# Recurrence of a gated linear attention: the next head's gate projection between scores and updates, running sums ahead of the chain of states

## The chip, the cores and the metric

The kernel runs on one core of one Trainium2 chip. The metric is device time in microseconds (us) of one execution, the median of several runs. The engines are named as the profile names them: PE is TensorE (matrix products), PEld its weight loads, DVE is VectorE, ACT is ScalarE, POOL is GpSimd, SP is SyncE, which only issues transfers here.

## What is computed

The program is two transformer blocks for one sequence of 512 tokens and a width of 1024, all in float32. The first block holds a gated linear recurrence with 8 heads of 128 keys and 128 values, a sparse attention, and a mixture of 32 experts; the second holds a forgetting attention, pooling, and a second mixture of experts. The change lies in the recurrence alone:

```python
def _hgrn2(q, f_raw, v, lb):
    ...
    f = lb + (1 - lb) * jax.nn.sigmoid(f_raw)
    log_f = jnp.log(f)
    k = 1 - f
    ...
    b = jnp.cumsum(lfc, axis=3)
    b_last = b[:, :, :, -1:, :]
    q_in = qc * jnp.exp(b)
    k_in = kc * jnp.exp(-b)
    k_end = kc * jnp.exp(b_last - b)
    att = jnp.einsum('nbhid,nbhjd->nbhij', q_in, k_in)
    att = jnp.where(causal, att, 0)
    o_intra = jnp.einsum('nbhij,nbhje->nbhie', att, vc)
    upd = jnp.einsum('nbhcd,nbhce->nbhde', k_end, vc)
    decay = jnp.exp(b_last[:, :, :, 0, :])
    def step(S, xs):
        q_n, dec_n, u_n = xs
        o_n = jnp.einsum('bhcd,bhde->bhce', q_n, S)
        S = dec_n[..., None] * S + u_n
        return S, o_n
```

A chunk has 32 tokens, so there are 16. The inputs q, f_raw, v and a gate g are projections of the same normalised activations by 128 columns of weights for each head. The gate's sigmoid is multiplied to the output in a later stage.

## The kernel before

Everything is written out by hand in `recurrence`: each engine has its own program, and semaphores named in a table `S` order them. A wait stands in an engine's program where it is written, and what is behind it on that engine waits too. The stage works head after head, 8 heads, as a software pipeline: while head n goes through its scores, updates, chain of states and outputs, the projections of head n+1 are made.

**PE.** `project_qf(n+1)` makes the q and f projections of the next head (8 products of 128x512 each, into the banks `proj[0]` and `proj[1]`, L615). `scores_and_updates(n)` transposes the decayed keys `k_end` into `tr_out` (L643), makes the scores (L648), then waits for the keys that ACT copies out of `tr_out` (`ktok_kept`) and makes 16 updates of the state, one for each chunk, in four banks `upd` (L658). `project_gv(n+1)` makes the next head's gate projection g (L615, into `proj[0]`) and value projection v (32 products of 128x128, L634, into `proj[1]`). `outputs(n)` waits for the masked scores (`att_ready`) and for the whole chain of states (`chain_done`) and sums the inner part (L665) and the part from the states (L670) in `tr_out`. In a loop over the heads this is: `project_qf(n+1)`, `scores_and_updates(n)`, `project_gv(n+1)`, `outputs(n)`.

**ACT.** In the loop: `keep_qf(n+1)` copies q (L697) and takes the sigmoid of f (L699); `keep_keys(n)` copies the transposed keys (L707); `keep_gate(n+1)` takes the sigmoid of the gate projection (L703); `log_decay(n+1)` takes the logarithm of the forget gate (L711); `decays(n+1)` waits for the running sums and for `chain_done` of head n, and takes three exponentials (L720, L721, L723); `keep_outputs(n)` copies the outputs and their squares (L728, L729). Sigmoid, logarithm and exponential each have a table load ahead of them in every head.

**DVE.** In the loop: `forget(n+1)` (L755, L758), `masked_scores(n)` (L772, L774), `chain(n)`, `running(n+1)`, `keep_values(n+1)` (L792, waits for `outputs_done` of head n, as `v_tok` is still read until then), `decayed(n+1)` (L797, L799) and `rest.multiply(n+1)`, a batch of a matrix-vector product that has nothing to do with the recurrence (L206). `chain(n)` is a copy (L779) and 14 steps that each need the one before, with a drain between them (L783). `running(n+1)` waits for the logarithm and makes a scan (L762) and a difference (L765).

**POOL** multiplies the keys to `k_end` (L827), and issues the loads of the batches for `rest.multiply`. **SP** loads the next head's four slices of weights, each when the projection that used the old one is done, in the order q, f, g, v.

Of the kernel before, what the change touches and what calls it, by code (L numbers as in the profile page):

```python
# [18 lines left out]
HEADS = 8  # L19
# [535 lines left out]
def recurrence(k, gate, squares, first_slices, rest, send_next):  # L555
# [13 lines left out]
    with ExitStack() as ctx:  # L569
# [26 lines left out]
        with nc.Block() as block:  # L596
            @block.sync
            def _(sp):
                opening.sync(sp, first_slices.send)
                with sp.Fori(1, HEADS) as n:  # L600
                    for s, a in enumerate(slices):
                        sp.wait_ge(S["used_" + a], n)
                        sp.dma_start(w[s], w_hg[n, s]).then_inc(S["loaded_" + a], 16)
                send_next(sp)

            @block.tensor
            def _(pe):
                opening.tensor(pe)

                def feature_major(s, a, bank, n, first=False):  # L610
                    pe.wait_ge(S["loaded_" + a], n * 16 + 16)
                    for kc in range(KC):
                        if first:
                            pe.wait_ge(opening.kept, kc + 1)
                        last = pe.matmul(proj[bank][:, :], w[s][:, kc, :], k.hT[:, kc, :],  # L615
                                         start=(kc == 0), stop=(kc == KC - 1))
                    last.then_inc(S["used_" + a], 1)

                def project_qf(n, first):
                    if not first:  # L620
                        pe.wait_ge(S["g_kept"], n)
                    feature_major(0, "q", 0, n, first)
                    if not first:
                        pe.wait_ge(S["v_kept"], n)
                    feature_major(1, "f", 1, n)

                def project_gv(n):
                    pe.wait_ge(S["q_kept"], n + 1)
                    feature_major(2, "g", 0, n)
                    pe.wait_ge(S["f_kept"], n + 1)  # L630
                    pe.wait_ge(S["loaded_v"], n * 16 + 16)
                    for c in range(TC):
                        for kc in range(KC):
                            last = pe.matmul(proj[1][:, c * P:(c + 1) * P], k.hT[:, kc, c * P:(c + 1) * P],  # L634
                                             w[3][:, kc, :], start=(kc == 0), stop=(kc == KC - 1))
                    last.then_inc(S["used_v"], 1)

                def scores_and_updates(n, first):
                    pe.wait_ge(S["kend_ready"], n + 1)
                    if not first:  # L640
                        pe.wait_ge(S["raw_kept"], n)
                    for c in range(TC):
                        last = pe.transpose(tr_out[:, c * P:(c + 1) * P], k_end[:, c * P:(c + 1) * P], k.const("ident"))  # L643
                    last.then_inc(S["keys_turned"], 1)
                    pe.wait_ge(S["qin_ready"], n + 1)
                    pe.wait_ge(S["kin_ready"], n + 1)
                    for c in range(TC):
                        last = pe.matmul(score[:, c * P:(c + 1) * P], k_in[:, c * P:(c + 1) * P],  # L648
                                         q_in[:, c * P:(c + 1) * P], start=True, stop=True)
                    last.then_inc(S["scores_done"], 1)  # L650
                    pe.wait_ge(S["ktok_kept"], n + 1)
                    pe.wait_ge(S["v_kept"], n + 1)
                    if not first:
                        pe.wait_ge(S["chain_done"], n)
                    for c in range(TC):
                        for r in range(QC):
                            rows = slice(r * HG_CHUNK, (r + 1) * HG_CHUNK)
                            last = pe.matmul(upd[r][:, c * P:(c + 1) * P], k_tok[rows, c, :], v_tok[rows, c, :], start=True, stop=True)  # L658
                    last.then_inc(S["updates_done"], 1)

                def outputs(n):
                    pe.wait_ge(S["att_ready"], n + 1)
                    pe.wait_ge(S["chain_done"], n + 1)
                    for c in range(TC):
                        last = pe.matmul(tr_out[:, c * P:(c + 1) * P], att[:, c, :], v_tok[:, c, :],  # L665
                                         start=True, stop=False, skip_group_check=True)
                        for r in range(QC):
                            ch = c * QC + r
                            if ch:
                                last = pe.matmul(tr_out[r * HG_CHUNK:(r + 1) * HG_CHUNK, c * P:(c + 1) * P],  # L670
                                                 q_in[:, ch * HG_CHUNK:(ch + 1) * HG_CHUNK], state[:, ch, :],
                                                 start=False, stop=True, skip_group_check=True)
                    last.then_inc(S["outputs_done"], 1)

                project_qf(0, True)
                project_gv(0)
                project_qf(1, False)
                scores_and_updates(0, True)
                project_gv(1)
                outputs(0)  # L680
                with pe.Fori(1, HEADS - 1) as n:
                    project_qf(n + 1, False)
                    scores_and_updates(n, False)
                    project_gv(n + 1)
                    outputs(n)
                scores_and_updates(HEADS - 1, False)
                outputs(HEADS - 1)

            @block.scalar
# [57 lines left out]
            def _(dve):  # L747
# [12 lines left out]
                def running(n):  # L760
                    dve.wait_ge(S["logf_ready"], n + 1)
                    dve.tensor_tensor_scan(b, k.const("chunk_cont"), logf, 0.0, ALU.mult, ALU.add).then_inc(S["b_ready"], 1)  # L762
                    dve.wait_ge(S["b_ready"], n + 1)
                    b_v = b.rearrange("p (n j) -> p n j", j=HG_CHUNK)
                    dve.tensor_tensor(left.rearrange("p (n j) -> p n j", j=HG_CHUNK),  # L765
                                      b_v[:, :, HG_CHUNK - 1:HG_CHUNK].broadcast_to([P, N_CHUNK, HG_CHUNK]), b_v,
                                      ALU.subtract).then_inc(S["left_ready"], 1)

                def masked_scores(n):

                    dve.wait_ge(S["scores_done"], n + 1)
                    dve.tensor_scalar(att.rearrange("p c i -> p (c i)"), score[:, :], 3e38, -3e38, ALU.min, ALU.max)  # L772
                    dve.drain()
                    dve.tensor_tensor(att, att,  # L774
                                      k.const("hg_causal").unsqueeze(1).broadcast_to([P, TC, P]), ALU.mult).then_inc(S["att_ready"], 1)

                def chain(n):
                    dve.wait_ge(S["updates_done"], n + 1)
                    dve.tensor_copy(state[:, 1, :], upd[0][:, 0:P])  # L779
                    for ch in range(1, N_CHUNK - 1):  # L780
                        dve.drain()
                        end = (ch + 1) * HG_CHUNK - 1
                        last = dve.scalar_tensor_tensor(out=state[:, ch + 1, :], in0=state[:, ch, :], scalar=eb[:, end:end + 1],  # L783
                                                        in1=upd[ch % QC][:, (ch // QC) * P:(ch // QC + 1) * P],
                                                        op0=ALU.mult, op1=ALU.add)
                    last.then_inc(S["chain_done"], 1)
# [8 lines left out]
                def decayed(n, first):  # L795
                    dve.wait_ge(S["eb_ready"], n + 1)
                    dve.tensor_tensor(q_in[:], q, eb, ALU.mult).then_inc(S["qin_ready"], 1)  # L797
                    dve.wait_ge(S["enb_ready"], n + 1)
                    dve.tensor_tensor(k_in[:], key, enb, ALU.mult).then_inc(S["kin_ready"], 1)  # L799
# [9 lines left out]
                with dve.Fori(0, HEADS - 1) as n:  # L809
                    forget(n + 1, False)  # L810
                    masked_scores(n)
                    chain(n)
                    running(n + 1)
                    keep_values(n + 1, False)
                    decayed(n + 1, False)
                    rest.multiply(dve, n + 1)
# [1626 lines left out]
```

## Time and profile before

| | us |
|---|---|
| median of 3 runs | 2218.34 |
| lowest and highest | 2217.14, 2220.13 |
| the profiled execution | 2220.23 |
| its span, first to last instruction | 2218.4 |
| the recurrence's first projection to its last output (L615 to L729) | 36.7 to 332.6 |
| one head in the loop | 34.84 |

The profile is of one execution. Its page gives the busy time of each engine, the span in 40 slices, the DMA queues and the costliest groups of instructions. The timeline lists instructions in order of time, like ones merged; the number in square brackets is the idle time of the engine before the row, and what ended it. A row on PE has a matmul's end modelled, so rows that follow without a wait overlap a little. "PEclk" is the granted clock of TensorE as a share of full speed, 2.4 GHz; its other level is 0.50, 1.2 GHz.

### The profile page before, as it was taken

To read this page: it belongs to the slowest core of one execution; us is meant where nothing else is said; L and a number is where in the kernel's file an instruction comes from. 1 tells how busy PE (TensorE), PEld (TensorE's weight loads), DVE (VectorE), ACT (ScalarE), POOL (GpSimd) and SP (SyncE) were. 2 spreads that over 40 slices of the span, in tenths; PEclk is the share of its full clock that TensorE was granted. 3 is DMA by queue.
4 is the path that set the end of the run, shared out by engine and by line. 5 is a ranking of instruction groups with operands and counts; after the bars stand their busy time and mean duration, and the time that the engine had idled before them with its cause. 6 is when DMAs were issued, how large, how long until landed. Compare 5 with 4: busy or idle time off the path is not lost. (4 is left out here: it accounts for less than half of the span.)

```text
span 2218.4 us, 20746 instructions
## 1 busy us (share of the span) xinstructions
PE 1760.1 (79%) x7276; PEld 883.5 (40%) x7276; DVE 614.7 (28%) x1582; ACT 441.0 (20%) x1034; POOL 85.4 (4%) x100
## 2 busy tenths in 40 slices
PE   5999979889999999546777877773699984777881
PEld 2655644456654444242232333321444634222320
DVE  5444445635530001430000000004314513000005
ACT  3332322034430000011111111111101501222221
POOL 1100000000000000000000000002000000000001
PEclk8999989999999999857999999996699995899895
DMA  8533327711207222435999999993221005699993
GB/s 352 179 137 134 112 105 292 284 61 42 76 29 205 97 76 86 177 142 227 427 427 427 428 427 427 427 428 122 77 73 59 27 21 243 264 425 425 425 383 124
DMA packets 67891, 493.46 MB, mean 222 GB/s; under 512 B 7816, under 2 KB 9032, under 8 KB 42481
## 3 DMA queue, kind: packets, MB, share of 16 engines
q1 hardware_dynamic: 51808, 404.37, 44.9%
q0 software_dynamic: 11408, 71.48, 9.0%
q10 hardware_dynamic: 4608, 16.78, 1.9%
q8 instruction: 36, 0.59, 0.1%
q14 instruction: 31, 0.25, 0.0%
HBM read 456.84 MB, written 39.88 MB: 224 GB/s over the span
## 5 line engine op out<-in xcount | busy, mean ns | idle before, releaser
L1852 PE MATMUL moe_up_ps<-moe_wu,moe_hg 128*64 128x512 f32 x1536 | 385.3, 660 | 119.4 <-DMA moe_wu<-in_exp_gate 43.3
L1852 PEld LDWEIGHTS moe_up_ps<-moe_wu,moe_hg 128*64 128x64 f32 x1536 | 135.1, 151 | 368.1 <-issue 361.4
L1869 PE MATMUL moe_res_ps<-moe_wd,moe_midT 128*64 128x512 f32 x768 | 176.9, 611 | 35.2 <-DMA moe_wd<-in_exp_down 19.9
L1913 DVE TENSOR_TENSOR moe_sig<-moe_sig,moe_up_ps 128x512 f32<-128x512 f32 (+1 forms) x32 | 17.7, 554 | 578.0 <-ACT moe_sig L1893 578.0
L615 PE MATMUL hg_proj<-hT,hg_w 128*128 128x512 f32 x384 | 170.9, 602 | 6.5 <-DMA hg_w<-in_w_hg 6.5
L1882 ACT ACTIVATE moe_hg<-moe_x_ps,mod,scale_ffn 128x128 f32<-128x128 f32 x256 | 92.7, 468 | 231.9 <-PE moe_x_ps L1836 231.9
L1869 PEld LDWEIGHTS moe_res_ps<-moe_wd,moe_midT 128*64 128x64 f32 x768 | 59.9, 139 | 131.7 <-issue 109.1
L1462 PE MATMUL mg_ps<-hT,xn 128*128 128x512 f32 x256 | 111.2, 592 | 1.1 <-PEq L1188 1.1
L615 PEld LDWEIGHTS hg_proj<-hT,hg_w 128*128 128x128 f32 x384 | 72.6, 192 | 95.0 <-issue 86.7
L2114 PE MATMUL p_ps<-hT,p_w 128*128 128x512 f32 x192 | 86.1, 611 | 1.1 <-PEq L486 1.1
L1893 ACT ACTIVATE moe_sig<-moe_up_ps 128x512 f32<-128x512 f32 (+1 forms) x32 | 15.7, 491 | 292.9 <-PE moe_up_ps L1852 292.9
L1462 PEld LDWEIGHTS mg_ps<-hT,xn 128*128 128x128 f32 x256 | 48.6, 190 | 62.6 <-issue 62.6
L1836 PE MATMUL moe_x_ps<-consts,hT 128*128 128x128 f32 x256 | 36.7, 289 | 44.5 <-DMA hT<-sent 44.5
L1488 DVE TENSOR_TENSOR mg_part<-mg_sig,mg_ps 128x512 f32<-128x512 f32 x16 | 11.0, 687 | 203.9 <-PE mg_ps L1462 203.9
L1900 ACT ACTIVATE moe_res<-moe_res_ps 128x512 f32<-128x512 f32 x64 | 34.7, 594 | 162.5 <-PE moe_res_ps L1869 162.5
L1216 PE MATMUL at_proj<-hT,at_wq_w 128*128 128x512 f32 x128 | 61.4, 607 | 0.9 <-PEq L1047 0.9
L964 PE MATMUL kv_ps<-hT,kv_w 128*128 128x512 f32 x128 | 58.9, 616 | 2.5 <-PEq L596 2.1
L215 DVE CUSTOM_DVE_ANT_0 rest_w<-rest_w,onT 128x1024 f32<-128x1024 f32 x48 | 56.2, 1220 | 16.2 <-DMA rest_w<-in_mod_rest 15.7
L634 PEld LDWEIGHTS hg_proj<-hg_w,hT 128*128 128x128 f32 x512 | 58.4, 192 | 3.8 <-issue 3.8
L1919 DVE TENSOR_TENSOR moe_mid<-moe_sig,moe_up_ps 128x512 f32<-128x512 f32 (+1 forms) x32 | 17.7, 554 | 149.3 <-PE moe_up_ps L1852 147.1
L634 PE MATMUL hg_proj<-hg_w,hT 128*128 128x128 f32 x512 | 58.5, 275 | 0.0
L2114 PEld LDWEIGHTS p_ps<-hT,p_w 128*128 128x128 f32 x192 | 37.6, 197 | 48.3 <-issue 48.3
(338 smaller groups left out, 2151.1 us busy)
## 6 DMA issues: line engine op xcount, KB each, us to landing
moe_wu<-in_exp_up SPq DMA_DIRECT2D x32, 2048.0 KB, 28.7
moe_wu<-in_exp_gate SPq DMA_DIRECT2D x32, 2048.0 KB, 19.2
moe_wd<-in_exp_down SPq DMA_DIRECT2D x32, 2048.0 KB, 20.7
moe_wu<-in_exp_in SPq DMA_DIRECT2D x32, 2048.0 KB, 19.7
moe_wd<-in_exp_down SPq DMA_DIRECT2D x32, 1024.0 KB, 13.4
rest_w<-in_mod_rest POOLq DMA_DIRECT2D x16, 1536.0 KB, 7.9
hg_w<-in_w_hg SPq DMA_DIRECT2D x32, 512.0 KB, 3.9
rest_w<-in_mod_rest POOLq DMA_DIRECT2D x8, 2048.0 KB, 9.1
```

What stands on the lines that cost most here:

```text
L215: dve.tensor_tensor_reduce(self.w[:, s, :], self.w[:, s, :], self.acts[:, 1, :], 1.0, 0.0, ALU.mult, ALU.add, self.k.mod_raw[:, at:at + 1])
L615: last = pe.matmul(proj[bank][:, :], w[s][:, kc, :], k.hT[:, kc, :], start=(kc == 0), stop=(kc == KC - 1))
L634: last = pe.matmul(proj[1][:, c * P:(c + 1) * P], k.hT[:, kc, c * P:(c + 1) * P], w[3][:, kc, :], start=(kc == 0), stop=(kc == KC - 1))
L964: last = pe.matmul(ps[s][:, :], w[s][:, kc, :], k.hT[:, kc, :], start=(kc == 0), stop=(kc == KC - 1))
L1216: last = pe.matmul(proj[:, :], wq[s][:, kc, :], k.hT[:, kc, :], start=(kc == 0), stop=(kc == KC - 1))
L1462: last = pe.matmul(ps[s][:, :], w[s][:, kc, :], sources[s][:, kc, :], start=(kc == 0), stop=(kc == KC - 1))
L1836: last = pe.transpose(x_ps[kc // 4][:, kc % 4 * P:(kc % 4 + 1) * P], xg[:, kc * P:(kc + 1) * P], k.const("ident"))
L1852: last = pe.matmul(up_ps[u][e * SLOTS:(e + 1) * SLOTS, :], hg[:, kc, e * SLOTS:(e + 1) * SLOTS], wu[u][b % u_sets[u]][e][:, kc, :], start= ...
L1869: last = pe.matmul(res_ps[side][e * SLOTS:(e + 1) * SLOTS, :], midT[:, f, e * SLOTS:(e + 1) * SLOTS], wd[b % d_sets][e][:, f, side * 512:( ...
L1882: last = act.activation(hg[:, kc, :], x_ps[kc // 4][:, kc % 4 * P:(kc % 4 + 1) * P], ACT.Identity, scale=scale[:, kc:kc + 1], bias=shift[: ...
L1900: last = act.activation(res[:, side * 512:(side + 1) * 512], res_ps[side][:, :], ACT.Copy)
L2114: last = pe.matmul(ps[s][:, :], w[s][:, kc, :], k.hT[:, kc, :], start=(kc == 0), stop=(kc == KC - 1))
```

## The change

`project_gv` is split into `project_g` and `project_v`, `scores_and_updates` into `scores` and `updates`. PE's order in a head becomes: q and f of the next head, scores, g of the next head, updates, v of the next head, outputs. On DVE the running sums of the next head stand ahead of the chain of states. No instruction is added or removed.

```diff
@@ -624,9 +624,11 @@
                         pe.wait_ge(S["v_kept"], n)
                     feature_major(1, "f", 1, n)
 
-                def project_gv(n):
+                def project_g(n):
                     pe.wait_ge(S["q_kept"], n + 1)
                     feature_major(2, "g", 0, n)
+
+                def project_v(n):
                     pe.wait_ge(S["f_kept"], n + 1)
                     pe.wait_ge(S["loaded_v"], n * 16 + 16)
                     for c in range(TC):
@@ -635,7 +637,7 @@
                                              w[3][:, kc, :], start=(kc == 0), stop=(kc == KC - 1))
                     last.then_inc(S["used_v"], 1)
 
-                def scores_and_updates(n, first):
+                def scores(n, first):
                     pe.wait_ge(S["kend_ready"], n + 1)
                     if not first:
                         pe.wait_ge(S["raw_kept"], n)
@@ -648,6 +650,8 @@
                         last = pe.matmul(score[:, c * P:(c + 1) * P], k_in[:, c * P:(c + 1) * P],
                                          q_in[:, c * P:(c + 1) * P], start=True, stop=True)
                     last.then_inc(S["scores_done"], 1)
+
+                def updates(n, first):
                     pe.wait_ge(S["ktok_kept"], n + 1)
                     pe.wait_ge(S["v_kept"], n + 1)
                     if not first:
@@ -673,17 +677,23 @@
                     last.then_inc(S["outputs_done"], 1)
 
                 project_qf(0, True)
-                project_gv(0)
+                project_g(0)
+                project_v(0)
                 project_qf(1, False)
-                scores_and_updates(0, True)
-                project_gv(1)
+                scores(0, True)
+                project_g(1)
+                updates(0, True)
+                project_v(1)
                 outputs(0)
                 with pe.Fori(1, HEADS - 1) as n:
                     project_qf(n + 1, False)
-                    scores_and_updates(n, False)
-                    project_gv(n + 1)
+                    scores(n, False)
+                    project_g(n + 1)
+                    updates(n, False)
+                    project_v(n + 1)
                     outputs(n)
-                scores_and_updates(HEADS - 1, False)
+                scores(HEADS - 1, False)
+                updates(HEADS - 1, False)
                 outputs(HEADS - 1)
 
             @block.scalar
@@ -809,8 +819,8 @@
                 with dve.Fori(0, HEADS - 1) as n:
                     forget(n + 1, False)
                     masked_scores(n)
+                    running(n + 1)
                     chain(n)
-                    running(n + 1)
                     keep_values(n + 1, False)
                     decayed(n + 1, False)
                     rest.multiply(dve, n + 1)
```

## Rows read from the trace of the kernel before

**Rows 1.** The page: PE's busy time; 40 slices of PE and of its granted clock.

```profile
PE 1760.1 (79%) x7276; PEld 883.5 (40%) x7276; DVE 614.7 (28%) x1582; ACT 441.0 (20%) x1034; POOL 85.4 (4%) x100
...
PE   5999979889999999546777877773699984777881
...
PEclk8999989999999999857999999996699995899895
```

**Rows 2.** Waits of PE, 45 to 335 us: who waited for whom, total, times, longest.

```profile
PE hg_tr_out L665 <- DVE hg_area L783: 10.5, 1, 10.5
PE hg_upd L658 <- ACT hg_area L707: 9.1, 7, 1.3
```

**Rows 3.** Windows of one head each, first and last of six: busy by engine, clock, DMA.

```profile
80.49:115.34 34.85, 33.54 (x195) 20.42 (x194) 15.88 (x33) 10.43 (x20) 1.85 (x2) 1.00 0.55 198
...
254.71:289.55 34.84, 33.54 (x196) 20.42 (x195) 15.87 (x33) 10.32 (x20) 1.85 (x2) 1.00 0.39 140
```

**Rows 4.** Timeline, PE and its weight loads in head 0: start, us, what.

```profile
80.93 1.06 PE L648 MATMUL hg_score<-hg_q_in,hg_k_in 128*128 128x128 f32 x8
83.30 1.17 PE L658 MATMUL hg_upd<-hg_area 32*128 32x128 f32 x32 [1.31 <-ACT hg_area L707]
84.40 7.13 PE L615 MATMUL hg_proj<-hT,hg_w 128*128 128x512 f32 x16
91.37 7.31 PE L634 MATMUL hg_proj<-hg_w,hT 128*128 128x128 f32 x64
...
98.41 0.30 PEld L665 LDWEIGHTS hg_tr_out<-hg_area 128*128 128x128 f32 x2
...
101.50 14.00 PE L615 MATMUL hg_proj<-hT,hg_w 128*128 128x512 f32 x32
```

**Rows 5.** Timeline, ACT in the same head.

```profile
82.07 0.69 ACT L699 ACTIVATE hg_area<-hg_proj,cols 128x512 f32<-128x512 f32 x1
82.65 0.59 ACT L707 ACTIVATE hg_area<-hg_tr_out 128x512 f32<-128x512 f32 x1
91.71 0.69 ACT L703 ACTIVATE ohT<-hg_proj,cols 128x512 f32 x1 [8.46 <-PE hg_proj L615]
92.41 1.28 ACT L711 ACT_TABLE_LOAD   x1
93.70 0.63 ACT L711 ACTIVATE hg_area<-hg_area 128x512 f32<-128x512 f32 x1
```

**Rows 6.** Timeline, DVE in the same head.

```profile
84.79 0.69 DVE L774 TENSOR_TENSOR hg_area<-hg_area,consts 128x512 f32<-128x512 f32 x1
85.40 0.28 DVE L779 COPY hg_area<-hg_upd 128x128 f32<-128x128 f32 x1
85.78 5.82 DVE L783 SCALAR_TENSOR_TENSOR hg_area<-hg_area,hg_upd 128x128 f32<-128x128 f32 x14
94.36 1.23 DVE L762 TENSOR_TENSOR_SCAN hg_area<-consts,hg_area 128x512 f32<-128x512 f32 x1 [2.77 <-ACT hg_area L711]
95.62 0.69 DVE L765 TENSOR_TENSOR hg_area<-hg_area 128x512 f32<-128x512 f32 x1
101.83 0.69 DVE L792 TENSOR_TENSOR hg_area<-hg_proj,value_bias 128x512 f32<-128x512 f32 x1 [5.51 <-PE hg_tr_out L670]
```

**Rows 7.** Timeline, end of the last head: DVE's chain and PE's first weight load behind it.

```profile
319.68 5.82 DVE L783 SCALAR_TENSOR_TENSOR hg_area<-hg_area,hg_upd 128x128 f32<-128x128 f32 x14
325.62 0.50 PEld L665 LDWEIGHTS hg_tr_out<-hg_area 128*128 128x128 f32 x2 [10.64 <-issue]
```

**Rows 8.** Windows: outputs of head 0 and of head 7; two stretches behind idle time.

```profile
98.41:101.50 3.09, 3.09 (x41) 1.82 (x39) 0.00 (x0) 0.00 (x0) 0.25 (x1) 1.00 0.49 164
325.65:330.94 5.29, 5.29 (x38) 2.79 (x38) 0.00 (x0) 0.00 (x0) 0.00 (x0) 0.50 0.22 94
...
1259.89:1263.09 3.20, 3.20 (x8) 1.09 (x10) 0.00 (x0) 0.00 (x0) 0.00 (x0) 0.50 0.99 420
1282.13:1285.33 3.20, 3.20 (x16) 1.40 (x18) 0.00 (x0) 0.00 (x0) 0.00 (x0) 1.00 1.01 430
```

**Rows 9.** Timeline, PE: the idle time ahead of those two stretches, in square brackets.

```profile
1259.89 8.70 PE L1852 MATMUL moe_up_ps<-moe_wu,moe_hg 128*64 128x512 f32 x32 [2.57 <-issue]
...
1282.13 4.08 PE L1869 MATMUL moe_res_ps<-moe_wd,moe_midT 128*64 128x512 f32 x18 [2.63 <-DMA moe_wd<-in_exp_down]
```

**Rows 10.** Windows: PE without a pause on products of 24 columns (L985).

```profile
432.02:437.10 5.08, 5.08 (x48) 5.08 (x46) 4.30 (x8) 0.00 (x0) 0.00 (x0) 1.00 0.40 167
437.20:441.00 3.80, 3.80 (x19) 3.70 (x18) 3.22 (x8) 0.00 (x0) 0.00 (x0) 0.50 0.00 0
```

## The prediction

> **What bounds the kernel now.** I read the page first: PE is busy for 79% of the span, and in the slices that hold the recurrence (36.7 to 332.6 us, slices 1 to 6) it stands at 9 in the four that hold nothing else, the clock at 9 [rows 1]. So in this stage only what PE does, or waits for, counts. I then read the stage head by head: 34.84 us a head, the same from the first to the sixth within 0.01 us, PE busy 33.54 of them, clock 1.00, DVE busy 15.88, ACT 10.4 [rows 3]. The 1.30 us left over are one wait. The list of PE's waits shows it: seven times 1.3 us, 9.1 us in all, PE ahead of the updates (L658), released by ACT's copy of the turned keys (L707); besides it there is only the 10.5 us at the end of the last head, where nothing is left to project [rows 2].
>
> The timeline of one head says why. Scores end at 80.93 + 1.06 = 81.99; the key copy stands on ACT behind the sigmoid of f and runs from 82.65 to 83.24, and the updates start at 83.30 [rows 4, 5]. Then PE runs without a hole: updates 1.10, g 6.97, v 7.04 (91.37 to the outputs' first weight load at 98.41), outputs 3.09, and q and f of the next head but one [rows 4]. The chain of states is done at 85.78 + 5.82 = 91.60, 6.8 us before the outputs need it: it is hidden under g and v [rows 4, 6]. That slack is what the change spends.
>
> **The change, part by part.**
>
> *Gate projection ahead of the updates.* Nothing is added, all 8 products of g keep their cost of 6.97 us. g needs q copied (done long before) and its weights (loaded a head earlier), so it starts where PE now falls idle. It overlaps the scores' end as it now overlaps the updates' end, by 83.30 + 1.17 - 84.40 = 0.07: start 81.99 - 0.07 = 81.92 [rows 4]. The updates then start at 81.92 + 6.97 = 88.89, when the keys (83.24) are long there: the wait of 1.30 us is gone. v starts at 89.99 and is done at 97.03, so PE could begin the outputs 98.41 - 97.03 = 1.38 us earlier than now. Taken alone that is 7 x 1.38 = 9.7 us gained. SP's load of the next g slice goes out 2.5 us earlier, in the same place in its queue; POOL's queue is not touched, and its products with the keys come from the exponentials, which PE needs 12 us later.
>
> *Running sums ahead of the chain.* This is the part with the price. DVE's program is in order: the chain of head n, free to start at about 90.0 when the updates are done, now stands behind the scan of head n+1, and that waits for the logarithm, which stands on ACT behind the gate's sigmoid. I take the distances from the rows as they are. From g's first product to the sigmoid is 91.71 - 84.40 = 7.31, so the sigmoid starts at 81.92 + 7.31 = 89.23. From there the table load of 1.28, the logarithm and the start of the scan take 94.36 - 91.71 = 2.65: the scan starts at 91.88 [rows 4 to 6]. Scan and difference last until 95.62 + 0.69 = 96.31, that is 1.95: 93.83. The chain starts 0.08 before the end of what stands before it (84.79 + 0.69 = 85.48 against 85.40) and takes 91.60 - 85.40 = 6.20: it is done at 93.83 - 0.08 + 6.20 = 99.95 [rows 6]. Behind a chain that ends last PE's first weight load comes 325.62 - 325.50 = 0.12 later [rows 7]: the outputs start at 100.07, and not at 98.41. So PE waits 100.07 - 97.03 = 3.0 us ahead of the outputs in place of 1.30 ahead of the updates, and each head is **1.66 us longer**, 7 heads 11.6 us. Heads 0 to 6 have this order; head 7 has no next head, and its tail stays as it is.
>
> Who else waits behind the late chain? ACT's exponentials of the next head now wait for it until 99.95 instead of 95.64, and end at about 101.7 (103.0 if their table load waits too). What they feed, the key product on POOL, q_in and k_in on DVE, is needed at the next transposes, some 14 us later. The value copy (L792) waits for the outputs now as then [rows 6]. ACT's copy of the outputs (L728) has them at 103.2, and is free by then. None of this is last.
>
> *The clock.* PE's wait gets from 1.3 to 3.0 us, and behind it come the outputs, narrow products of 32 columns of weights. At 1.30 us the clock stayed at 1.00 in every head [rows 3]. No row shows this stage with a wait of 3 us, so I bound it. Lower end: nothing. The 2.63 us of idle time ahead of 1282.13 left the next 3.2 us at 1.00 [rows 8, 9]. Upper end: the 2.57 us ahead of 1259.89 were followed by 3.2 us at 0.50, which costs half of them, 1.6; and the outputs of the last head, at 0.50, took 5.29 us against 3.09, which is 2.2 more [rows 8, 9]; both together 3.8 a head. Of 21 such pauses of 2.5 to 3.0 us between 415 and 2120 us that began at the high clock, 12 were followed by a fall and 9 not; two of them stand in the rows. Here I expect the fall in nearly every head, since outputs do little to hold the clock: 5 us of products of 24 columns without any pause ended at 0.50 too [rows 10], and the 5.29 us of the last head's outputs did not bring it back [rows 8]. I take 2.0 a head, near to the outputs' own 2.2, since they are what stands behind the pause: 7 x 2.0 = **14.0 us**.
>
> The Trainium skill speaks here too ("TensorE: Matmul & The Clock Gate", section "Why this matters for your kernels"): it advises against idle gaps of more than about 3 us between bursts of products. By that rule a pause of 3.0 us sits on the edge, the fall may stay out, and the time is that of the second rival below. The rows with 2.57 us of idle time and a fall behind it speak against it.
>
> *Sum.* 11.6 + 14.0 = 25.6 us longer. The profiled execution took 2220.2 with a span of 2218.4; it lies 1.9 above the median of 2218.3. From the profile 2220.2 + 25.6 = 2245.8, from the median 2243.9. The stages after the recurrence are the same and only start later. Forecast: **2244 us**.
>
> **The rivals.**
>
> *Faster: the chain fits under v.* If the chain were done before v's end at 97.03, only the removed wait would count: 2218.3 - 9.7 = 2208.6. The place is the sequence from the end of g to the end of the chain, sigmoid to last state, 99.95 - 89.23 = 10.7 us; it has to shrink by 2.9. From 1.3 us shorter on, the sign turns. For it: the updates lie ready on DVE for longer than now. Against it: each piece is a row of one engine with its own duration, and the 14 steps are bound to each other, 5.82 us in heads 0 and 7 alike [rows 6, 7]. 3%.
>
> *The late chain alone, the clock holds:* 2218.3 + 11.6 = 2229.9. For it: 9 of the 21 pauses. Against it: what stands behind the pause here. 14%.
>
> *The clock stays low into the next q as well*, the upper bound: 7 x (1.66 + 3.8) = 38 us, 2256. For it: the last head's outputs left it at 0.50. Against it: 14 us of full products follow in every head, and such work has run at 1.00 in all six heads [rows 3]. 6%.
>
> *It does less than it says*: the two waits trade one for one, as when the scan did not wait for the gate (an earlier logarithm by 1.7 us), 2218, within 0.2%. ACT's order is not touched by the diff, so there is no reason for it. 3%.
>
> **How the numbers follow.** Forecast 74%, rivals 3, 14, 6 and 3%. A measurement of this kernel tells about 0.2%, 4.4 us, from no change. Slower by more holds the forecast and the second and third rival, 94%; within 3%; faster 3%. The range reaches from the second rival, less 1 us for the spread of the runs, to a forecast with 1 us more a head: 2229 to 2251.
>
> **What would show it.** In the profile after, PE's wait ahead of L658 is gone, and a wait of about 3 us stands ahead of the outputs (L665), released by DVE's chain (L783), seven times. The chain starts right behind the difference (L765). A head lasts 36.5 us if the clock holds and about 38.5 if it falls, and windows over the outputs then show 0.50. I am wrong if the outputs wait for nothing, if the scan starts before the gate's sigmoid, or if heads stay at 34.8 us.

## The result, and the profile after

The changed kernel took 2247.82 us, median of 4 runs (2247.35 to 2255.01), against 2219.24 of the kernel before beside it. The ratio is 1.0132, 95% interval 1.0104 to 1.0160: 28.6 us slower, forecast 25.6. The profiled execution has a span of 2245.6 against 2218.4, 27.2 more.

The line numbers are those of the changed kernel, up to ten higher than before: L645 transposes, L650 scores, L662 updates, L636 v, L669 and L674 outputs; on ACT L713 the gate's sigmoid, L721 the logarithm, L730 the exponentials; on DVE L772 and L775 the running sums, L789 and L793 the chain.

The list of PE's waits in the recurrence, 45 to 365 us of the changed kernel (who waited for whom: us in total, times, longest), answers to [rows 2]:

```profile
PE hg_tr_out L669 <- DVE hg_area L793: 26.4, 8, 8.3
PE kv_ps L974 <- PEq L596: 2.1, 1, 2.1
PE hg_tr_out L645 <- ACT xn L739: 1.9, 1, 1.9
```

The seven waits ahead of the updates are gone from it. (PEq is PE's sequencer, and its row is the start of the next stage. The 1.9 us ahead of the last head's transposes stood in the list of before as well.) In their place PE waits eight times for DVE's chain (L793) ahead of the outputs (L669): 8.3 us in the last head, as before a little over 10, and 26.4 - 8.3 = 18.1 us in seven heads, 2.6 each.

Head 0 on the timeline (start, us, what), PE, ACT and DVE, answers to [rows 4 to 6]:

```profile
80.96 1.06 PE L650 MATMUL hg_score<-hg_q_in,hg_k_in 128*128 128x128 f32 x8
81.86 7.03 PE L615 MATMUL hg_proj<-hT,hg_w 128*128 128x512 f32 x16
88.82 1.17 PE L662 MATMUL hg_upd<-hg_area 32*128 32x128 f32 x32
89.92 7.41 PE L636 MATMUL hg_proj<-hg_w,hT 128*128 128x128 f32 x64
99.95 0.46 PE L669 MATMUL hg_tr_out<-hg_area 128*128 128x128 f32 x2 [2.62 <-DVE hg_area L793]
...
103.01 14.00 PE L615 MATMUL hg_proj<-hT,hg_w 128*128 128x512 f32 x32
```

```profile
89.06 0.69 ACT L713 ACTIVATE ohT<-hg_proj,cols 128x512 f32 x1 [5.79 <-PE hg_proj L615]
89.77 1.28 ACT L721 ACT_TABLE_LOAD   x1
91.06 0.63 ACT L721 ACTIVATE hg_area<-hg_area 128x512 f32<-128x512 f32 x1
99.87 1.28 ACT L730 ACT_TABLE_LOAD   x1 [8.18 <-issue]
```

```profile
84.83 0.69 DVE L784 TENSOR_TENSOR hg_area<-hg_area,consts 128x512 f32<-128x512 f32 x1
91.72 1.23 DVE L772 TENSOR_TENSOR_SCAN hg_area<-consts,hg_area 128x512 f32<-128x512 f32 x1 [6.20 <-ACT hg_area L721]
92.98 0.69 DVE L775 TENSOR_TENSOR hg_area<-hg_area 128x512 f32<-128x512 f32 x1
93.59 0.28 DVE L789 COPY hg_area<-hg_upd 128x128 f32<-128x128 f32 x1
93.97 5.83 DVE L793 SCALAR_TENSOR_TENSOR hg_area<-hg_area,hg_upd 128x128 f32<-128x128 f32 x14
```

Read it from the bottom: DVE has nothing to do for 6.20 us while it waits for the logarithm, though the updates that the chain needs are through at 88.82 + 1.17 = 89.99. So the chain starts at 93.59, 3.6 us after it could, ends at 99.80, and PE, whose values were done at 89.92 + 7.41 = 97.33, starts the outputs at 99.95.

Windows of one head each (from transposes to transposes, the edge at 156.00 being 0.14 us early; busy time of PE, PEld, DVE, ACT, POOL, then the granted clock), the first two of six, and windows over the outputs of heads 0 and 1, answer to [rows 3] and [rows 8]; then the q and f products behind the outputs of head 1, and the transposes of head 7, in the changed kernel and in that of before:

```profile
80.53:116.85 36.32, 33.70 (x196) 20.34 (x195) 16.00 (x33) 10.44 (x20) 1.86 (x2) 1.00 0.52 190
116.85:156.00 39.15, 36.56 (x195) 21.60 (x194) 15.88 (x33) 10.33 (x20) 1.85 (x2) 0.91 0.30 109
...
99.83:102.92 3.09, 2.97 (x38) 1.81 (x38) 0.00 (x0) 2.95 (x4) 0.00 (x1) 1.00 0.09 37
136.10:140.20 4.10, 3.96 (x30) 2.27 (x30) 0.00 (x0) 2.95 (x4) 0.99 (x1) 0.57 0.05 20
```

```profile
141.11 15.19 PE L615 MATMUL hg_proj<-hT,hg_w 128*128 128x512 f32 x32
...
335.78 1.09 PE L645 MATMUL hg_tr_out<-consts,hg_k_end 128*128 128x128 f32 x4 [1.93 <-ACT xn L739]
```

```profile
312.55 0.63 PE L643 MATMUL hg_tr_out<-consts,hg_k_end 128*128 128x128 f32 x4 [1.93 <-ACT xn L729]
```

In head 0 the outputs come at the high clock, and the head is 36.32 us long, 1.48 more than the 34.84 of before: that is the late chain alone. In head 1 the outputs run at 0.57, mostly at the low level, the 32 products of q and f behind them take 15.19 us where they took 14.00 behind head 0, and the head has 39.29 (116.85 to the next transposes at 156.14). Over heads 0 to 6 the transposes of head 7 come 335.78 - 312.55 = 23.2 us later than before. The rest of the 27.2 us arises behind the recurrence, in the next stage. One piece of it is a wait for weights, which the same stage had before as 0.40 us, and the other is the 16 products behind that wait, 8.83 us against 7.13; first the row of the changed kernel, then that of before:

```profile
375.36 8.83 PE L974 MATMUL kv_ps<-hT,kv_w 128*128 128x512 f32 x16 [2.29 <-DMA kv_w<-in_w_kv]
```

```profile
349.94 7.13 PE L964 MATMUL kv_ps<-hT,kv_w 128*128 128x512 f32 x16 [0.40 <-DMA kv_w<-in_w_kv]
```

By the end of these products the changed kernel is 384.19 - 357.07 = 27.1 us behind, which is all of it. The granted clock in them is 0.80 (375.36 to 384.02) against 1.00 (349.94 to 356.91).

### The profile page after: what moved, and what is told of

Read it like the earlier page. It is cut to its first block and busy times, and to the rows that moved or that the text cites. A ratio compares the mean times of both kernels' runs of the same rounds, so it can differ in the third digit from the quotient of the medians.

```text
span 2245.6 us, 20746 instructions
## 1 busy us (share of the span) xinstructions
PE 1780.8 (79%) x7276; PEld 890.2 (40%) x7276; DVE 615.2 (27%) x1582; ACT 441.5 (20%) x1034; POOL 85.5 (4%) x100
## 5 line engine op out<-in xcount | busy, mean ns | idle before, releaser
L615 PE MATMUL hg_proj<-hT,hg_w 128*128 128x512 f32 x384 | 175.7, 616 | 6.5 <-DMA hg_w<-in_w_hg 6.5
L636 PE MATMUL hg_proj<-hg_w,hT 128*128 128x128 f32 x512 | 59.2, 276 | 0.0
L636 PEld LDWEIGHTS hg_proj<-hg_w,hT 128*128 128x128 f32 x512 | 57.9, 192 | 1.3 <-issue 0.5
## 6 DMA issues: line engine op xcount, KB each, us to landing
moe_wu<-in_exp_up SPq DMA_DIRECT2D x32, 2048.0 KB, 28.6
```

## The experiments

The theory had two terms: the chain is late because the scan ahead of it waits for the logarithm, which stands behind the gate; and the pause that PE gets by it lets the clock fall. The rivals: that moving g costs by itself, that the order on DVE is harmless, that all of it is lateness and the clock costs nothing.

**Each half of the change alone.** First PE's half, with DVE's order as before; the diff is against the changed kernel, and `...` marks what is left out here and in the diffs below:

```diff
...
                     masked_scores(n)
-                    running(n + 1)
                     chain(n)
+                    running(n + 1)
...
```

> Only PE's half of the change: g of the next head between scores and updates; the chain of states stands ahead of the running sums on DVE, as before. Theory (the scan ahead of the chain is what costs): the updates end at about 90.0 in head 0, the chain runs from 90.05 to 96.25, v ends at 97.0, the outputs wait for nothing, the clock stays at 1.00, a head lasts about 33.5 us; 7 x 1.38 = 9.7 us less than before, 2209.5. Rival (moving g between scores and updates costs by itself, whatever DVE does): no gain or a loss, 2219 to 2248.

Measured: 2213.88 us against 2222.35, ratio 0.9965 (0.9947 to 0.9983). It ran once more beside another kernel:

> PE's half alone once more, beside the run with the last batch late: 9 us below the kernel before, heads of 33.47 us, clock 1.00 in the loop.

2211.72 against 2222.58, ratio 0.9950 (0.9933 to 0.9968). The timeline of head 0 in that second run, DVE and PE, and windows over two heads:

```profile
90.19 0.29 DVE L789 COPY hg_area<-hg_upd 128x128 f32<-128x128 f32 x1 [4.54 <-PE hg_upd L662]
90.58 5.83 DVE L793 SCALAR_TENSOR_TENSOR hg_area<-hg_area,hg_upd 128x128 f32<-128x128 f32 x14
96.32 1.22 DVE L772 TENSOR_TENSOR_SCAN hg_area<-consts,hg_area 128x512 f32<-128x512 f32 x1
...
90.05 7.41 PE L636 MATMUL hg_proj<-hg_w,hT 128*128 128x128 f32 x64
97.30 0.39 PE L669 MATMUL hg_tr_out<-hg_area 128*128 128x128 f32 x2
...
80.66:114.12 33.46, 33.46 (x195) 20.26 (x194) 15.89 (x33) 10.44 (x20) 1.86 (x2) 1.00 0.57 210
114.12:147.59 33.47, 33.47 (x195) 20.27 (x194) 15.89 (x33) 10.33 (x20) 1.85 (x2) 1.00 0.36 126
```

DVE now waits for PE's updates, the chain is done at 96.41, 0.9 us before the outputs at 97.30, and PE is busy for the whole of each head, 33.46 of 33.46 us, with the clock at 1.00 although v and the narrow outputs follow each other. A head is 1.38 us shorter than before. PE's half is a gain, and the rival that moving g costs by itself falls.

Then DVE's half, with PE's order as before (the same two lines exchanged in the kernel before):

```diff
...
                     masked_scores(n)
-                    chain(n)
                     running(n + 1)
+                    chain(n)
...
```

> Only DVE's half of the change: running sums ahead of the chain, PE's order as before. Theory: the scan still waits for the gate's sigmoid and the logarithm until 94.36, the chain ends at 94.36 + 1.95 - 0.08 + 6.20 = 102.4, the outputs start 4.1 us later than before: 7 x 4.1 = 29 us, and the clock falls behind pauses of 3.9 us for another 14 to 20: 2262 to 2268; the wait of 1.3 us ahead of the updates is still there. Rival (the order on DVE is harmless, the cost came with g): 2219.

Measured: 2274.33 us, ratio 1.0232 (1.0208 to 1.0256), 6 to 12 us above what was expected. PE and DVE in head 0, and two heads:

```profile
94.78 1.22 DVE L762 TENSOR_TENSOR_SCAN hg_area<-consts,hg_area 128x512 f32<-128x512 f32 x1 [8.88 <-ACT hg_area L711]
...
97.02 5.82 DVE L783 SCALAR_TENSOR_TENSOR hg_area<-hg_area,hg_upd 128x128 f32<-128x128 f32 x14
...
102.99 0.77 PE L665 MATMUL hg_tr_out<-hg_area 128*128 128x128 f32 x2 [3.91 <-DVE hg_area L783]
...
80.91:122.78 41.87, 36.66 (x195) 21.84 (x194) 15.88 (x33) 10.44 (x20) 1.85 (x2) 0.92 0.46 162
122.78:165.89 43.11, 37.92 (x196) 22.29 (x194) 15.89 (x33) 10.33 (x20) 1.85 (x2) 0.88 0.31 108
```

The head starts 0.42 us later in this run than in the profile before (transposes at 80.91, not 80.49); beside that the outputs come 102.99 - 0.42 - 98.51 = 4.06 us later, as worked out. The rest of a head's 7.0 to 8.3 us goes, by subtraction, to the clock, at 0.92 and 0.88 over whole heads: 3 to 4 us a head where 2 to 2.9 were expected. So the change joins a gain on PE and a larger loss on DVE. The two do not simply add: alone they are -8.5 to -10.9 us and +52.0, together +28.6, for with g earlier the logarithm is earlier too, and the scan of head 0 starts at 91.72 with both halves and at 94.78 with DVE's alone.

**The logarithm ahead of the gate.** The changed kernel with two lines exchanged on ACT, so that the scan has what it waits for before the updates are done:

```diff
...
+                    log_decay(n + 1)
                     keep_gate(n + 1)
-                    log_decay(n + 1)
                     decays(n + 1, False)
...
```

> The changed kernel, and on ACT the logarithm of the next head ahead of the gate's sigmoid, not behind it. Theory (the scan is late because the logarithm stands behind the gate): the logarithm is done at about 85.3, the scan runs right behind the masked scores, the chain right behind the updates from 90.05 to 96.25, under v; a fourth table load in each head (1.28 us on ACT, which has 6 us free there) costs nothing; the clock stays at 1.00; 2209.5. Rival (the scan and difference, 1.95 us, or the order on DVE cost by themselves): 2219 or above; if the table load delays the gate enough to hold up q: a wait ahead of L615.

Measured: 2213.25 us, ratio 0.9959 (0.9946 to 0.9973). ACT and DVE in head 0:

```profile
83.37 1.28 ACT L721 ACT_TABLE_LOAD   x1
84.67 0.63 ACT L721 ACTIVATE hg_area<-hg_area 128x512 f32<-128x512 f32 x1
89.12 1.28 ACT L713 ACT_TABLE_LOAD   x1 [3.83 <-PE hg_proj L615]
...
85.52 1.22 DVE L772 TENSOR_TENSOR_SCAN hg_area<-consts,hg_area 128x512 f32<-128x512 f32 x1
86.77 0.69 DVE L775 TENSOR_TENSOR hg_area<-hg_area 128x512 f32<-128x512 f32 x1
90.14 0.29 DVE L789 COPY hg_area<-hg_upd 128x128 f32<-128x128 f32 x1 [2.68 <-PE hg_upd L662]
```

The running sums still stand ahead of the chain, and cost nothing: they fill the time in which DVE would wait for the updates. The fourth table load in a head (ahead of L713) comes only when the gate's products are done, and so delays the gate by its 1.28 us, for which nothing on PE waits. Heads are 33.47 us long in this kernel too (transposes at 80.61 and 114.08). So it is not the order on DVE that costs, and not the 1.95 us of scan and difference; it is that the scan waits for a logarithm that waits, on ACT, for the gate.

**The pause filled.** To part lateness from clock, the changed kernel got products whose results nobody reads in PE's pause ahead of the outputs of heads 0 to 6. They add work and leave none out:

```diff
...
                     pe.wait_ge(S["att_ready"], n + 1)
+                    if fill:
+                        for _ in range(3):
+                            pe.matmul(score[:, :], k.const("ident"), k.hT[:, 0, :], start=True, stop=True)
                     pe.wait_ge(S["chain_done"], n + 1)
...
```

> The changed kernel with three products of 128x512 more in each of heads 0 to 6, whose results nobody reads (into the bank of the scores, after the masked scores are kept), in the pause ahead of the outputs: 3 x 0.86 = 2.57 us of the 2.6 us. It tells lateness and clock apart. Theory (two terms, 11 us of late chain and the rest clock): the clock stays at 1.00 from head to head, a head lasts 36.4 us, 2219 + 11 = 2230, some 17 us less than the changed kernel. Rival (all of it is lateness, the clock's fall is hidden or costs nothing): 2247, as the changed kernel.

Measured: 2232.05 us against 2222.35, ratio 1.0044 (1.0024 to 1.0064): with more work the kernel is faster than the changed one, which had 1.0132. Two other fills follow: one product for three (`range(1)`), and nine of 24 columns, here against the kernel with three:

```diff
...
-                        for _ in range(3):
-                            pe.matmul(score[:, :], k.const("ident"), k.hT[:, 0, :], start=True, stop=True)
+                        for _ in range(9):
+                            pe.matmul(score[:, 0:24], k.const("ident"), k.hT[:, 0, 0:24], start=True, stop=True)
...
```

> The changed kernel with one product of 128x512 (0.86 us) in the pause, so that about 1.75 us of 2.6 stay idle. Lateness is the same as with three. If the length of the pause decides and 1.75 us is short enough (1.30 us never cost anything in the kernel before): heads of 36.2 us, about 2231. If any pause ahead of the narrow outputs is enough: the clock falls in most heads, 38 to 39 us, about 2247. In between: in some heads only, 2232 to 2240.

> The changed kernel with nine products of 128x24 in the pause ahead of the outputs of heads 0 to 6, results unread (score bank, after the masked scores are kept); by the L985 rows (64 of them in 9.0 us, two to a product) they take 9 x 0.28 = 2.5 us, as long as the three wide products of the earlier run. PE is busy all through in both. Theory A (narrow products do little to hold the clock): it falls behind the pause as in the changed kernel, some heads 38 to 39 us, 2240 to 2248. Theory B (an idle PE is what lets the clock fall, whatever fills the time): 1.00 throughout, heads of 36.2 us, as the run with wide products, about 2231.

Measured against 2222.58: one wide product 2242.35, ratio 1.0087 (1.0057 to 1.0117), a little above the 2232 to 2240 expected for falls in some heads; nine narrow ones 2244.09, ratio 1.0099 (1.0062 to 1.0137). Heads 0 and 1 of the three kernels, three wide products, one wide product, nine narrow ones, each with what stands ahead of head 1's outputs (L672 in these kernels, and L796 the chain):

```profile
79.81:116.06 36.25, 36.25 (x201) 21.32 (x200) 16.05 (x33) 10.43 (x20) 1.85 (x2) 1.00 0.52 191
116.06:152.28 36.22, 36.22 (x201) 21.32 (x200) 16.06 (x33) 10.32 (x20) 1.85 (x2) 1.00 0.32 117
...
132.70 2.74 PE L669 MATMUL hg_score<-hT,consts 128*128 128x512 f32 x6
```

```profile
81.02:117.27 36.25, 34.59 (x197) 20.56 (x196) 16.05 (x33) 10.43 (x20) 1.85 (x2) 1.00 0.52 192
117.27:156.62 39.35, 37.72 (x198) 21.86 (x197) 15.89 (x33) 10.32 (x20) 1.85 (x2) 0.91 0.33 116
...
136.57 0.49 PE L672 MATMUL hg_tr_out<-hg_area 128*128 128x128 f32 x2 [1.63 <-DVE hg_area L796]
```

```profile
80.54:116.79 36.25, 35.66 (x213) 22.34 (x212) 16.05 (x33) 10.44 (x20) 1.85 (x2) 1.00 0.51 188
116.79:155.96 39.17, 38.60 (x213) 23.65 (x212) 15.88 (x33) 10.33 (x20) 1.85 (x2) 0.91 0.32 112
...
133.43 2.09 PE L669 MATMUL hg_score<-hT,consts 128*128 128x24 f32 x18
136.09 0.49 PE L672 MATMUL hg_tr_out<-hg_area 128*128 128x128 f32 x2 [0.57 <-DVE hg_area L796]
```

With three wide products all six heads have 36.22 to 36.25 us at 1.00: lateness is 36.23 - 34.84 = 1.39 us a head, 9.7 in seven, and the rival that it is everything falls. With one wide product 1.63 us stay idle, and the clock falls in two of the six heads (39.35 and 39.28 us; the other four 36.23 to 36.25). With the narrow ones PE is idle for 0.57 us only, less than in the kernel before, and the clock falls in four of six. The shorter head 6 has 24.40 us between transposes with the three wide products, 25.24 with one, and 24.40 with the narrow ones: so the clock falls in none, three and four of seven heads, and in time one wide and nine narrow products are not apart, as their intervals overlap.

So it isn't the idle time alone that decides: 0.57 us had falls, where the 1.30 us ahead of the updates in the kernel before had none. What PE did around the idle time is the reading that is left, and the runs show it in part only. The narrow fill took 2.09 us and left 0.57 idle where the wide one took 2.74 and left nothing, so narrow and wide were not compared at one length; and narrow neighbours alone are not enough, as the 1.30 us stood between scores and updates, and v and outputs without a pause held 1.00.

**The last batch behind the last chain.** On top of PE's half alone, an attempt at the wait that is left in the last head. The loop on DVE ends one head earlier, its last pass is written out without the batch, and the batch comes behind the last chain:

```diff
...
                 masked_scores(HEADS - 1)
                 chain(HEADS - 1)
+                rest.multiply(dve, HEADS - 1)
```

> The run with PE's half alone (g ahead of the updates, chain ahead of the running sums), and on DVE the last batch of the matrix-vector product behind the last head's chain, not ahead of its masked scores. In that run the batch takes 303.03 to 308.07 on DVE while the last scores are ready at about 304.7 and the updates at 306.8. Theory: the last chain ends at about 313.0 and not at 315.9, 2.8 us gained, and the batch has until the next stage; 2206 where that run gives 2209. Rival: the next stage's batches land later (their loads wait for this one) and DVE gives it back there: no gain over that run.

Measured: 2219.04 us against 2222.58, ratio 0.9978 (0.9957 to 0.9998), where PE's half alone, beside it, had 0.9950: 7 us lost, though the intervals touch, where 3 were to be gained. DVE, POOL, ACT and PE at the end of the stage:

```profile
307.41 5.83 DVE L793 SCALAR_TENSOR_TENSOR hg_area<-hg_area,hg_upd 128x128 f32<-128x128 f32 x14
...
318.15 1.11 POOL L201 DMA_DIRECT2D rest_w<-in_mod_rest  x2 [16.91 <-DVEq L207]
...
319.75 0.61 ACT L739 ACTIVATE xn<-hg_tr_out 128x512 f32<-128x512 f32 x1
...
329.97 2.05 PE L981 MATMUL kv_ps<-hT,kv_w 128*128 128x512 f32 x2 [11.30 <-PEq L596]
```

The chain ends at 313.24, 2.6 us earlier than the 315.86 of the first run with PE's half alone, as expected. But the next stage starts at 329.97, 9.6 us after ACT's last copy. POOL's two loads of 1.5 MB, which the batch releases, went out at 318.15 and landed after 8.5 us in the median. With PE's half alone they had gone out at 308.23, and the next stage started 0.3 us after the last copy. That the start of the next stage waited for them is the nearest reading, though 318.15 + 8.5 leaves 3.3 us up to 329.97 without a cause; no run parted it from others, and it stays open.

## Why the prediction was right

The forecast of 2244 for 2247.8 rested on two terms, and the runs show both. That the sum came so near is in part luck: the two terms were taken 2.4 us too large, and 4.0 us behind the recurrence were not forecast.

- *The wait ahead of the updates goes.* Right: gone from the list of waits. Alone it is worth 1.38 us a head by the windows (34.84 - 33.46), the very 1.38 of the prediction.
- *The chain becomes last.* Right, and so is each station: scan forecast at 91.88 and found at 91.72, end of the chain 99.95 and 99.80, the outputs' first weight load 100.07 and 99.92. PE's pause was put at 3.0 us between weight loads and is 2.78 there (2.62 by the products' modelled ends). The late chain costs 1.39 us a head, not 1.66: 9.7 us in place of 11.6. (Among the rivals, the sign would turn with a chain 1.66 us shorter, the lateness of a head, and not with 1.3.)
- *The clock.* 23.2 us up to the transposes of head 7, less 9.7, leave 13.5 us in heads 0 to 6, 1.9 a head, where 2.0 was taken. The fall does not come in every head: head 0 kept 1.00, and the others lost 1.1 to 3.2 us each. The middle of two far ends was lucky in its size, and it was put in the wrong place in part: 5.6 of the 13.5 us lie in the q and f products behind the outputs of heads 1 to 5 (in head 1, 15.19 us against 14.00), which the prediction had only in its third rival. Its reason, that outputs and other narrow products don't hold the clock, is shown in part: with a narrow fill the clock fell, but the outputs without a pause ahead of them ran at 1.00.
- *What follows.* Not forecast: 4.0 us more behind the recurrence, 27.2 less 23.2: the wait of 2.29 us for weights shown above, and the slower products behind it. The prediction let the later stages only start later. What sets that wait was not followed up; it is 2.38 us with one wide product in the pause and absent with nine narrow ones, so it does not go by how late the stage starts. And 4 us is little beside the 20 us over which single runs of the kernel before lie (2215.67 to 2235.64 in one set).
- *The rivals.* That the clock holds was worked out as 2229.9; with the pause filled the kernel took 2232.05. That the chain fits under v was worked out as 2208.6; the two kernels in which it does took 2211.7 to 2213.9, with a kernel before of 2222.4 and 2222.6 beside them. As differences from before that is 11.6 worked out and 9.7 measured, and -9.7 worked out and -8.5 to -10.9 measured. Both rivals were priced well. What kept the chain from fitting under v was the row on which the prediction put its weight, the logarithm behind the gate on ACT; what kept the clock from holding was the pause, which the fills show.
- *The rule on idle gaps.* The Trainium skill ("TensorE: Matmul & The Clock Gate", section "Why this matters for your kernels") sets about 3 us as the gap to avoid. Here the clock fell behind pauses of 2.6 us, and of 1.63, and even of 0.57 behind narrow products. The measurement decides: to stay under about 3 us was not enough here, with the narrow outputs behind the gap or, as in the first of [rows 9], with products 512 wide behind it.

The kernel with PE's half alone beats both: 0.3 to 0.5% faster than before, and the changed kernel is 1.7 to 1.8% slower than it by the ratios (1.0132 / 0.9965 and 1.0132 / 0.9950 less one).

## What to carry to other kernels

When a producer is moved earlier on one engine and its consumer's place is exchanged on another, price the two halves apart: here the first was worth 1.4 us a head, and the second, put on top of it, cost twice that and the clock. Before an instruction is put ahead of a long chain, follow what it waits for, back through every engine's order, to the event that releases it; here two lines exchanged on ACT turn the loss into the gain. And a pause on PE can cost more than its length: here the clock fell behind pauses of 0.57 to 2.6 us ahead of the narrow outputs, in three to six of seven heads.

## What the runs showed of the hardware

The granted clock depended on more than idle time. With 2.09 us of narrow products in the pause PE was busy for 35.66 to 38.82 us of heads of 36.24 to 39.39 us, idle for 0.57 us in each, and the clock still fell in four of six heads; with 2.74 us of wide products in the same place and no idle time it never did. A head with a fall was 1.5 or about 3 us longer than one without (37.70, or 39.17 and 39.39, against 36.24).

The table load ahead of the exponential did not wait for the running sums in the kernel before (it ran right behind the logarithm). In the changed kernel it came at 99.87, just after the chain's end at 99.80, and not in the 8.18 us that ACT was free ahead of it. It cost PE nothing here: the next transposes, which need what comes of the exponentials, start at 116.85 without a wait.
